# The split input of w_out and w_down moves into the buffer of the normalised input

**Trace summary.** One profiled execution on the slowest core, in us unless ns is written; L12 is line 12 of the kernel. 1 busy time (PEld: TensorE's weight loads), 2 busy tenths in 40 slices (PEclk: granted clock), 3 DMA queues, 4 the chain that ended last, 5 costly groups with the idle time before them and its releaser, 6 DMA issues.

```text
span 1922.4 us, 27659 instructions
## 1 busy us (share of the span) xinstructions
PE 1880.7 (98%) x10429; PEld 1603.4 (83%) x10429; DVE 1062.6 (55%) x1309; ACT 849.6 (44%) x1032; POOL 452.9 (24%) x241
## 2 busy tenths in 40 slices
PE   6999999999999999999999999999999999999997
PEld 5888899876877888888888887888888888888886
DVE  4766654432545576555555437666666666633334
ACT  5454443432554344444444445444444444444444
POOL 4221442200222112222221123222222222112213
PEclk9999999999998999999999999999999999999999
DMA  6555543333444446666666754666666666655553
GB/s 185 161 169 155 154 132 111 111 108 99 141 122 143 135 144 183 186 186 191 190 186 188 255 185 138 195 184 189 195 187 185 194 185 188 218 186 185 184 188 130
DMA packets 263141, 324.46 MB, mean 169 GB/s; under 512 B 16747, under 2 KB 230181, under 8 KB 262181
## 3 DMA queue, kind: packets, MB, share of 16 engines
q1 hardware_dynamic: 263076, 323.58, 55.1%
HBM read 321.44 MB, written 2.10 MB: 168 GB/s over the span
## 4 chain that ended last, share of the span: by engine, by line
PE 93%; DVE 3%; ACT 1%; issue 1%; POOL 1%; SPq 1%; DMA 0%; DVEq 0%; ACTq 0%; POOLq 0%
PE ps L507 92%; ACT w_hi L351 1%; DVE w_lo L356 1%; DVE xs L1639 0%; DMA raw<-in_w_in_dram 0%; PE ps L765 0%; SPq L435 0%; ACT xnT L896 0%; PE ps L596 0%; POOL nlv L1756 0%; SPq L438 0%; DVE acc L1467 0%; PE ps L571 0%; DVE x L1622 0%; DVE dmax L1324 0%
## 5 line engine op out<-in xcount | busy, mean ns | idle before, releaser
L507 PE MATMUL ps<-xnT,w_hi 128*128 128x512 f32 (+1 forms) x2960 | 1046.1, 396 | 8.8 <-DVE xnT L1197 4.8
L351 ACT ACTIVATE w_hi<-raw 128x1024 fp32r<-128x1024 f32 (+1 forms) x601 | 632.9, 1058 | 853.8 <-PE ps L507 845.5
L356 DVE TENSOR_TENSOR w_lo<-raw,w_hi 128x1024 fp32r<-128x1024 f32 (+1 forms) x451 | 564.4, 1258 | 547.4 <-ACT w_hi L351 546.1
L507 PE MATMUL ps<-xnT,w_lo 128*128 128x256 f32 (+1 forms) x2960 | 832.2, 281 | 0.0
L356 POOL TENSOR_TENSOR w_lo<-raw,w_hi 128x1024 fp32r<-128x1024 f32 x150 | 365.9, 2439 | 1386.5 <-ACT w_hi L351 1386.5
L507 PEld LDWEIGHTS ps<-xnT,w_hi 128*128 128x128 f32 (+1 forms) x2960 | 556.5, 188 | 138.7 <-issue 6.9
L507 PEld LDWEIGHTS ps<-xnT,w_lo 128*128 128x128 f32 (+1 forms) x2960 | 561.5, 190 | 0.2
L507 PE MATMUL ps<-w_hi,side 128*128 128x512 f32 x960 | 303.8, 397 | 0.0
L507 PEld LDWEIGHTS ps<-w_hi,side 128*128 128x128 f32 x960 | 180.8, 188 | 45.3 <-DVE side L1579 0.7
L507 PE MATMUL ps<-w_lo,side 128*128 128x512 f32 x480 | 190.3, 396 | 0.0
L507 PE MATMUL ps<-w_hi,xnT 128*128 128x512 f32 x512 | 172.4, 404 | 1.9 <-DVE w_lo L356 1.9
(11 more groups left out here) (318 smaller groups left out, 1310.3 us busy)
## 6 DMA issues: line engine op xcount, KB each, us to landing
raw<-in_w_in_dram SPq DMA_DIRECT2D x256, 512.0 KB, 3.8
raw<-in_w_up_dram SPq DMA_DIRECT2D x176, 512.0 KB, 3.9
raw<-in_w_down_dram SPq DMA_DIRECT2D x88, 512.0 KB, 4.3
raw<-in_w_out_dram SPq DMA_DIRECT2D x32, 512.0 KB, 4.4
raw<-in_w_fox_proj_dram SPq DMA_DIRECT2D x16, 512.0 KB, 3.4
raw<-in_w_gdn_proj_dram SPq DMA_DIRECT2D x16, 512.0 KB, 4.2
raw<-in_w_ml_proj_dram SPq DMA_DIRECT2D x16, 512.0 KB, 3.7
x_in<-in_x_dram SPq DMA_DIRECT2D x2, 1024.0 KB, 6.4
```

The lines of the kernel that those rows point to most:

```text
L351: act.activation(w_hi[:, s, 0:n], raw[:, s, 0:n], ACT.Copy).then_inc(hi_ready[s], 1)
L356: eng.tensor_tensor(w_lo[:, s, 0:n], raw[:, s, 0:n], w_hi[:, s, 0:n], ALU.subtract).then_inc(lo_ready[s], 1)
L507: return pe.matmul(o, l, r, start=start, stop=stop)
```

**Old kernel.**

| quantity | value |
|---|---|
| time, median of 3 executions | 1923.83 us (1922.74 to 1927.65) |
| span of the profiled execution (its time is not listed apart from the three) | 1922.4 us |
| TensorE matmul, busy | 1880.7 us, 98% |
| TensorE weight load, busy | 1603.4 us, 83% |
| VectorE, busy | 1062.6 us, 55% |
| ScalarE, busy | 849.6 us, 44% |
| GpSimd, busy | 452.9 us, 24% |
| mean granted TensorE clock | 0.989 |
| chain that ended last, share of TensorE | 93% |

**Computes.**

```python
xn = rmsnorm(x, norm_mix_g)
p = split_cols(xn @ w_in)
...
y = (gates[:, :, 0] * (y_fox @ w_fox_proj) + gates[:, :, 1] * (y_gdn @ w_gdn_proj)
     + gates[:, :, 2] * (y_ml @ w_ml_proj))
x = x + y.astype(x.dtype) @ w_out          # 2048 x 2048

xn = rmsnorm(x, norm_ffn_g)
hid = causal_dwconv(xn @ w_up, ffn_conv_w)
u, gt = hid[..., :D_FF], hid[..., D_FF:]
return x + (jax.nn.silu(gt) * u) @ w_down  # 5632 x 2048
```

**Change tried.** The split inputs go to `xnT`. For w_out all 16 k-tiles have a place of their own there, and are split four at a time; the loop of TensorE over w_out is written out. For w_down the first two k-tiles stay in `side`, and the other 42 go in pairs through a ring of three places of two k-tiles each in `xnT`; the loops run over three pairs (12 pieces) where they ran over one.

```diff
 N5 = N4 + 2 * FKT
+RING = 3
+DOWN_ROUNDS = (FKT // 2 - 1) // RING
+assert DOWN_ROUNDS * RING == FKT // 2 - 1
...
-            def row_chunk(c, it, first, tiles=(0, 1), free=None):
-                s, k2, half = c % SLOTS, (c - N2) // 2 % 2, (c - N2) % 2
+            def row_chunk(c, it, x, first, tiles=(0, 1), free=None):
+                s, half = c % SLOTS, (c - N2) % 2
...
                     for q in range(2):
-                        last = three(ps[:, 4 * tt + 2 * half + q, :], side[:, k2, :], tt, s,
+                        last = three(ps[:, 4 * tt + 2 * half + q, :], x, tt, s,
...
-            def last_rows(c0, n):
+            def last_rows(c0, x2, n):
...
                     if tt == 0:
-                        if half == 0:
-                            pe.wait_ge(S["side_ready"], n - 1 + k2)
+                        pe.wait_ge(S["side_ready"], n)
...
                     for q in range(2):
-                        last = three(ps[:, 4 * tt + 2 * half + q, :], side[:, k2, :], tt, s,
+                        last = three(ps[:, 4 * tt + 2 * half + q, :], x2[:, k2, :], tt, s,
...
             pe.wait_ge(pair_read[0], 2 * (GROUPS // 2) + 1)
-            for j in range(4):
-                if j % 2 == 0:
-                    pe.wait_ge(S["side_ready"], j // 2 + 1)
-                row_chunk(N2 + j, 0, j < 2, (1, 0), (pair_read[1], 2 * (GROUPS // 2) + 1) if j == 0 else None)
-            with pe.Fori(0, KT // 2 - 2) as i:
-                for j in range(4):
-                    if j % 2 == 0:
-                        pe.wait_ge(S["side_ready"], i * 2 + (j // 2 + 3))
-                    row_chunk(N2 + 4 + j, i, False)
-            last_rows(N3 - 4, KT)
+            for j in range(2 * KT - 4):
+                if j % 8 == 0:
+                    pe.wait_ge(S["side_ready"], j // 8 + 1)
+                if j < 4:
+                    row_chunk(N2 + j, 0, xnT[:, j // 2, :], j < 2, (1, 0),
+                              (pair_read[1], 2 * (GROUPS // 2) + 1) if j == 0 else None)
+                else:
+                    row_chunk(N2 + j, 0, xnT[:, j // 2, :], False)
+            last_rows(N3 - 4, xnT[:, KT - 2:KT, :], 4)
...
             pe.wait_ge(up_read[0], FF // 512 + 1)
+            pe.wait_ge(S["side_ready"], 5)
             for j in range(4):
-                if j % 2 == 0:
-                    pe.wait_ge(S["side_ready"], KT + j // 2 + 1)
-                row_chunk(N4 + j, 0, j < 2, (0, 1), (up_read[1], FF // 512 + 1) if j == 0 else None)
-            with pe.Fori(0, FKT // 2 - 2) as i:
-                for j in range(4):
-                    if j % 2 == 0:
-                        pe.wait_ge(S["side_ready"], i * 2 + (KT + j // 2 + 3))
-                    row_chunk(N4 + 4 + j, i, False)
-            last_rows(N5 - 4, KT + FKT)
+                row_chunk(N4 + j, 0, side[:, j // 2, :], j < 2, (0, 1), (up_read[1], FF // 512 + 1) if j == 0 else None)
+            def ring_round(i, n):
+                for j in range(n):
+                    if j % 4 == 0:
+                        pe.wait_ge(S["side_ready"], i * RING + (6 + j // 4))
+                    row_chunk(N4 + 4 + j, i * RING, xnT[:, j // 2, :], False)
+            with pe.Fori(0, DOWN_ROUNDS - 1) as i:
+                ring_round(i, 4 * RING)
+            ring_round(DOWN_ROUNDS - 1, 4 * RING - 4)
+            last_rows(N5 - 4, xnT[:, 2 * RING - 2:2 * RING, :], 5 + FKT // 2 - 1)
...
                     step(name, n)
-            def side_first(src, ready):
-                act.wait_ge(*ready)
-                for kt in range(2):
-                    f(side[:, kt, 0:SEQ], src[:, kt, :], ACT.Copy).then_inc(S["side_hi"], 1)
-            def side_hi(c, it, kt_ap, slot):
-                act.wait_ge(chunk_used[c % SLOTS], c // SLOTS + 1 + it)
-                f(side[:, slot, 0:SEQ], kt_ap, ACT.Copy).then_inc(S["side_hi"], 1)
+            def mixed_hi(n):
+                f(xnT[:, 4 * n:4 * n + 4, 0:SEQ], yT[:, 4 * n:4 * n + 4, :], ACT.Copy).then_inc(S["side_hi"], 1)
             def gates_round(i, last=False):
-                if last:
-                    side_first(yT, (S["y_ready"], GROUPS + 8))
...
                             ins.then_inc(S["gate_sig"], 1)
+                        if last and q == 3 and t == 4:
+                            chunk_done(act, N2 - 3)
+                            act.wait_ge(S["y_ready"], GROUPS + 24)
+                            mixed_hi(0)
...
             gates_round(GROUPS // 2 - 1, last=True)
+            mixed_hi(1)
+            mixed_hi(2)
+            act.wait_ge(S["y_ready"], GROUPS + 32)
+            mixed_hi(3)
             def norm_rows(p, after):
...
                     split_hi(act, N2 + SLOTS + j, i)
-                    if j % 2:
-                        side_hi(N2 + j, i, yT[:, bass.ds(i * 2 + (2 + j // 2), 1), :].rearrange("p a b -> p (a b)"), j // 2)
...
             def up_round(i, last=False):
                 if last:
-                    side_first(hT, (S["h_ready"], 1))
+                    act.wait_ge(S["h_ready"], 1)
+                    f(side[:, :, 0:SEQ], hT[:, 0:2, :], ACT.Copy).then_inc(S["side_hi"], 1)
...
             up_round(FF // 512 - 1, last=True)
-            with act.Fori(0, FKT // 2 - 1) as i:
-                for j in range(4):
-                    split_hi(act, N4 + SLOTS + j, i)
-                    if j % 2:
-                        side_hi(N4 + j, i, hT[:, bass.ds(i * 2 + (2 + j // 2), 1), :].rearrange("p a b -> p (a b)"), j // 2)
+            with act.Fori(0, DOWN_ROUNDS) as i:
+                for j in range(4 * RING):
+                    split_hi(act, N4 + SLOTS + j, i * RING)
+                    if j % 4 == 0:
+                        b = j // 4
+                        chunk_done(act, N4 + j - 1, i * RING)
+                        if b == 0:
+                            act.wait_ge(S["h_ready"], FF // 256)
+                        f(xnT[:, 2 * b:2 * b + 2, 0:SEQ], hT[:, bass.ds(i * (2 * RING) + (2 + 2 * b), 2), :],
+                          ACT.Copy).then_inc(S["side_hi"], 1)
...
-            def side_lo(n, it, kt_ap, slot):
-                dve.wait_ge(S["side_hi"], n + 1 + it)
-                tt_(side[:, slot, SEQ:2 * SEQ], kt_ap, side[:, slot, 0:SEQ], ALU.subtract).then_inc(S["side_ready"], 1)
+            def side_lo(n, x, src):
+                dve.wait_ge(S["side_hi"], n)
+                tt_(x[:, :, SEQ:2 * SEQ], src, x[:, :, 0:SEQ], ALU.subtract).then_inc(S["side_ready"], 1)
+            def mixed_lo(n):
+                side_lo(n + 1, xnT[:, 4 * n:4 * n + 4, :], yT[:, 4 * n:4 * n + 4, :])
             def gates_round(i, last=False):
-                if last:
-                    for kt in range(2):
-                        side_lo(kt, 0, yT[:, kt, :], kt)
...
                         if t == 5:
+                            if last and q == 3:
+                                mixed_lo(0)
...
             gates_round(GROUPS // 2 - 1, last=True)
+            for n in range(1, 4):
+                mixed_lo(n)
...
                         split_lo(dve, N2 + SLOTS + j, i)
-                    if j % 2:
-                        side_lo(2 + j // 2, i * 2, yT[:, bass.ds(i * 2 + (2 + j // 2), 1), :].rearrange("p a b -> p (a b)"), j // 2)
             def add_quarter(p, c0, tt, half):
...
             def up_round(i, last=False):
                 if last:
-                    for kt in range(2):
-                        side_lo(KT + kt, 0, hT[:, kt, :], kt)
+                    side_lo(5, side, hT[:, 0:2, :])
...
             up_round(FF // 512 - 1, last=True)
-            with dve.Fori(0, FKT // 2 - 1) as i:
-                for j in range(4):
+            with dve.Fori(0, DOWN_ROUNDS) as i:
+                for j in range(4 * RING):
                     if not on_pool(N4 + SLOTS + j):
-                        split_lo(dve, N4 + SLOTS + j, i)
-                    if j % 2:
-                        side_lo(KT + 2 + j // 2, i * 2, hT[:, bass.ds(i * 2 + (2 + j // 2), 1), :].rearrange("p a b -> p (a b)"), j // 2)
+                        split_lo(dve, N4 + SLOTS + j, i * RING)
+                    if j % 4 == 1:
+                        b = j // 4
+                        side_lo(i * RING + (6 + b), xnT[:, 2 * b:2 * b + 2, :],
+                                hT[:, bass.ds(i * (2 * RING) + (2 + 2 * b), 2), :])
```

**Outcome.** About level: a run takes 0.35% less time than it did.

The changed kernel took 1924.53 us (median of 20 executions, 1913.4 to 1930.91) against 1928.08 us (20 executions, 1921.92 to 1935.82) for the kernel before: a ratio of 0.9965, 95% interval 0.9949 to 0.9981, so it is some 6.7 us faster (0.0035 x 1928), by the interval 3.7 to 9.8 us; the medians differ by 3.55 us, the means by 5.4. Both spread by more than that: one and the same w_up loop took about 488 us in some profiled executions and 499 us in others, and in the two profiles compared here it took the shorter time in both. The profiled execution of the changed kernel took 1918.68 us, its span is 1917.0 us against 1922.4.

The account below looks back on a forecast made before the run. The prediction took TensorE to bound both touched stages and expected nothing from their steady parts; a 2.0 us wait at the start of w_out gave 1923.8 + 2.0 = 1925.8 us, range 1922.3 to 1929.0.

Parts of the forecast that it names:

- The steady stages: In w_out and w_down: TensorE, busy 80.00 of 80 us at full clock, sets the end; nothing expected from the change.
- The start of w_out: First split made later because the normalised input's buffer comes free late; TensorE waits about 2.0 us.
- the subtraction: Ahead of w_out's first matmul: 1.22 us at the same width, ending about 1076.8.
- the copy ahead of the subtraction: At w_out's start on ScalarE, behind the weight copy: 1.04 us at width 1024, ending near 1075.5.
- The clock: Idle time lowers the clock for 7 us at both stage starts, 3.5 us lost each: 1934.8 us; chance of slower 0.08.
- The start of w_down: Second pair ready about 1674, TensorE wants it near 1676.4; no wait.
- The sum: Whole kernel: 1923.8 + 2.0 = 1925.8 us; chance 0.87 for within 0.3%.

**Why the prediction was wrong.**

**The steady stages.** The prediction took it that w_out and w_down could not gain, because the matmuls were the same in number and shape and TensorE was busy for 80 of 80 us at full clock. This is the step that failed, and it turned the sign. Busy all the time did not mean at its shortest distance: 200 us of w_down hold 855 matmuls before and 884 after, so one comes every 226.7 ns instead of 234.4. The main cause of the measured gain is the address from which the stationary operand (the input that a weight load puts into TensorE) is read. The old two-slot buffer starts 224 bytes over a multiple of 256 in each partition, the buffer of the normalised input 128 over. With the old kernel untouched but for its two-slot buffer moved by 160 bytes, to 128 over, w_down came to the same 884, and the time to 0.9952 of the kernel before (0.9928 to 0.9977). With the buffer of the normalised input moved by 32 bytes in the changed kernel, its wide pieces and loops left as they are, w_down fell back to 859 matmuls, 233.3 ns, and by 128 bytes to 862, 232.5 ns. And within the changed kernel the first 48 matmuls of w_down, which still load from the two-slot buffer at 224 over, come every 234.1 ns, and the rest, from the other buffer, every 226.7. What the change was made of, the wider pieces and fewer instructions, moved the distance by 1.1 ns at most where the rest was the same. The gain is 7.9 us in w_down, and in w_out the stage became 1.6 us shorter in spite of a slow beginning. The rows that could have warned stood in the trace before: for the same operation, matmuls that loaded from the two-slot buffer (`side`) showed a median of 397 ns, and those that loaded from the buffer of the normalised input (`xnT`), in the w_in stage, 389 to 391 (shortest, median and longest in ns, then first and last start in us):

```profile
L507 PE MATMUL ps<-w_hi,side x960: 390/397/507, 1074.8 to 1912.3; 128*128 128x512 f32 x192
...
L507 PE MATMUL ps<-w_hi,xnT x512: 387/391/776, 311.3 to 658.6; 128*128 128x512 f32 x171
...
L507 PE MATMUL ps<-w_lo,xnT x256: 387/389/628, 311.7 to 658.4; 128*128 128x512 f32 x128
```

The rows of the weight loads do not show it: their median is 188 ns from either buffer.

The Trainium skill, "TensorE: Matmul & The Clock Gate", section "Back-to-back issue gap", states that in a stream of weight loads and matmuls the spacing is set by both operations. This case agrees so far as the address of the loaded operand alone moved the distance between 226.7 and 234.4 ns. The section's figures for 512 columns, 512 / 2.4 + 2.5 = 215.8 ns for a single matmul and about 131 ns in a sustained stream, are not reached by w_out or w_down in any of these float32 kernels; the shortest mean distance measured is 226.7, and the measurement decides.

**The start of w_out.** The prediction had TensorE wait 2.0 us for the first split, since the buffer of the normalised input comes free too late to split ahead. The mechanism held; TensorE waited 2.65 us. The term that was too small is the subtraction, put at 1.22 us: it took 2.55, because a GpSimd subtraction ran until 1078.25 us and the one on VectorE ended 1.09 us after that. That the sum missed by 0.65 us only is luck: the copy ahead of the subtraction was expected to end 0.7 us after TensorE wanted the first split, and ended just before TensorE ran out of work (1076.75 us against 1076.79), so one error hid half of the other. The trace before holds the same collision just behind the start of w_out, with a subtraction of 1.73 us that ended 1.08 us after GpSimd's:

```profile
1074.43 2.40 POOL L356 TENSOR_TENSOR w_lo<-raw,w_hi 128x1024 fp32r<-128x1024 f32 x1 [9.77 <-ACT w_hi L351]
...
1076.18 1.73 DVE L356 TENSOR_TENSOR w_lo<-raw,w_hi 128x1024 fp32r<-128x1024 f32 x1
...
1162.57 1.22 DVE L1622 TENSOR_TENSOR x<-x,ps 128x1024 f32<-128x1024 f32 x1 [1.59 <-PE ps L507]
```

The last row is an addition on VectorE with one operand from `ps`, the matmul's accumulator; a GpSimd operation ran from 1161.12 to 1163.54, and it still took 1.22 us.

**The clock.** The strongest way to a slower kernel was that such idle time lowers the granted clock, at the start of both stages, with 3.5 us lost each time. It happened at w_out alone and was smaller: after 2.65 us of idle time the granted clock stood at 0.53 and 0.62 in two windows of 2 us, matmuls came 427 ns apart, and 1.7 us were lost. The length of the idle time alone does not settle it: in the changed kernel with the buffer of the normalised input moved by 128 bytes TensorE sat idle for 3.32 us at the same place, and the granted clock stayed at 1.00; with that buffer moved by 32 bytes it sat idle for 3.87 us, and the clock stood at 0.50. What decides stays open.

**The start of w_down.** No wait was expected there, with the second pair ready about 2 us ahead. It held: the subtraction of that pair ended at 1676.58 us, and TensorE came to it at 1678.66.

**The sum.** Predicted were +2.0 us; the parts that the trace shows are +2.65 us of idle time, -7.9 us in w_down and -1.6 us in w_out, the lowered clock included, together -6.9. The ratio of 0.9965 (0.9949 to 0.9981) is 6.7 us. That the measured 1924.53 us lies only 1.3 us from the predicted 1925.8 is luck: the sum started from 1923.83 us, the median of three executions, where twenty of the same kernel give 1928.08. By the medians the change was -3.55 us, 5.55 from the forecast of +2.0, and the low start hid 4.25 of that.

**What to carry to other kernels.**

Where a stage is bound by matmuls that each load their stationary operand, compare the distance between starts with that of the same shape elsewhere in the trace; a busy share of 100% does not say that it is the shortest. If two buffers differ, look at their start addresses before anything else, and try a shift of some bytes by itself: here 160 bytes in one line gave a ratio of 0.9952 (0.9928 to 0.9977), the whole new dataflow 0.9965 (0.9949 to 0.9981). And when a buffer moves, a part of what is measured may be its new address, so a control that moves only the address belongs beside every change of buffers.

**What the runs showed of the hardware.**

- The distance of float32 matmuls of 512 columns went with the rest modulo 256 of the stationary operand's start: 226.7 ns at 128, 228.8 at 64, 232.5 to 234.4 at 0, 32, 160 and 224. The streamed weights stayed at a rest of 128, so whether it is this rest by itself or its relation to that of the streamed operand was not tried; nor does any run say what in the chip makes the difference. Both starts with the short distance are also 128 over a multiple of 512, so the runs do not tell 256 from 512. The two-slot buffer and that of the normalised input, 152,064 bytes apart, gave the same count at the same rest of 128, so the place at large made no difference.
- The distance does not wander: at a rest of 128 it repeats as 227, 227, 226 ns, at 224 as 231, 234, 235, 234, 231, 238, 237 ns, all through the stage, and with the same figures in the first matmuls of w_down in the changed kernel.
- The w_up loop, whose code and addresses are the same in the kernel before and in those where only the two-slot buffer was moved, went through 400 us with about 2310 matmuls in some profiled executions and with 2266 in others, at a granted clock of 1.00 and without a wait. That is 1.9%, more than the effect studied here. With the buffer of the normalised input 32 bytes further in the changed kernel ten times lay within 6.0 us (1922.63 to 1928.63), and 128 bytes further, with 2280 matmuls, within 4.4 us (1933.45 to 1937.84); without a move the twenty times of the changed kernel lay within 17.5 us. What picks one or the other stays open.
- A VectorE subtraction with both operands in SBUF (the memory of these buffers) that met a GpSimd subtraction ended 1.08 to 1.09 us after it at the start of w_out, in the kernel before (1.73 us long) and in the changed one (2.55 us), where it takes 1.22 us alone.
